# Square roots in the norms, x in quarters, and an earlier chain of decays in a streaming encoder trunk

## The diff under test

- The inverse roots (x's norm, head norms, key norms, kv norm, query norms) were `Exp(-0.5 * Ln(v))` on ScalarE and one Newton step on VectorE. Now ScalarE makes `Sqrt(v)`, and VectorE the reciprocal and the same Newton step.
- x is loaded in four quarters in place of a quarter, a quarter and a half, the large parts by SyncE between the first weight chunks (x0, chunk, x1, chunk, chunk, x2, chunk, x3), the small ends by ScalarE's queue. Four of its 16 column blocks are turned ahead of the first products (six before), and each product waits for its own block.
- The diagonals are made one step earlier on VectorE, and the product with them comes one chunk later on TensorE.
- In `rows_1` and `rows_2` the buffers `F`, `u`, `M` lie elsewhere. `rows_2` no longer waits for the stores of the pairs, `rows_1` waits for the gates and not for the last transposes. Some memsets (`set_pads`) move behind `rows_2`. Dummy `Exp`s are put ahead of and behind these rows.
- Head 0's values are split (`high_values`, `high_tails`, `low_values`) ahead of and beside the last chunk of that stage; GpSimd stores the last pairs first.
- In the attention layer, events of groups 2 and 3 move from steps 17, 17, 18, 20 to 17, 18, 19, 21.

```diff
-        def newton(dve, own, y, v, t):
+        def inverse_root(dve, own, y, root, v, t):
+            own.done(dve.reciprocal(y, root))
+            own.wait()
             own.done(dve.tensor_tensor(t, y, y, ALU.mult))
...
-        TURN0, BESIDE0 = range(0, 6), {0: range(6, 9), 1: range(9, 12), 2: range(12, 14), 3: range(14, 16)}
+        TURN0, BESIDE0 = range(0, 4), {0: range(4, 8), 1: range(8, 11), 2: range(11, 14), 3: range(14, 16)}
...
-                for n, j in enumerate(START):
-                    if n == 1:
-                        sp.wait_ge(x_in[0], 80)
-                    xm_load(Count(n), Count(0), j)
+                def x_load(b):
+                    part = slice(b * D // 4, (b + 1) * D // 4)
+                    sp.dma_start(x_tok[META:P, 0, part], i["x_prompt"][0, 0:112, part]).then_inc(x_in[b], 16)
+                    sp.dma_start(x_tok[:, 1, part], i["x_prompt"][0, 112:240, part]).then_inc(x_in[b], 16)
+                FIRST = ("x0", 0, "x1", 1, 2, "x2", 3, "x3")
...
                 def inverse_rms():
                     act.wait_ge(rms_dve, 2)
-                    own.done(act.activation(small[:, 3, :], small[:, 2, :], ACT.Ln))
-                    own.wait()
-                    act.activation(small[:, 4, :], small[:, 3, :], ACT.Exp, scale=-0.5).then_inc(rms_act, 1)
+                    act.activation(small[:, 3, :], small[:, 2, :], ACT.Sqrt).then_inc(rms_act, 1)
...
                     act.activation(row["l"][:, :], row["e"][:, :], ACT.Ln, bias=1.0).then_inc(g_act, 1)
+                    act.wait_ge(g_act, 2)
+                    act.activation(row["e"][:, 0:1], ones[0:HEADS, 0:1], ACT.Exp)
...
                     if j == 5:
+                        own.done(act.activation(row["l"][:, 0:1], ones[0:HEADS, 0:1], ACT.Exp))
                         by_token(h, (4, 5, 6, 7))
                     if j == 6:
                         rows_1()
+                        high_values(Count(0))
+                        high_tails(Count(0))
                     if j == 7:
                         rows_2()
...
-                    if n == 4:
+                    if n == 3:
                         mean_eps()
-                    if n == 5:
+                    if n == 4:
                         diagonals()
...
                 def rows_1():
-                    wait(dve, post_ready, 8 * HEADS)
+                    wait(dve, skip_stored, 16 * HEADS)
...
                 def rows_2():
-                    wait(dve, skip_stored, 16 * HEADS)
-                    wait(dve, pair_stored, 48 * HEADS)
+                    wait(dve, post_ready, 8 * HEADS)
+                    own.done(dve.memset(turned_rows[:, :], 0.0))
...
                     if j == 5:
                         rows_1()
-                        set_pads()
                     if j == 6:
                         rows_2()
                     if j == 7:
+                        low_values(Count(0))
                         take_z(n, 2, tile)
+                        set_pads()
...
-                    if n == 5:
+                    if n == 6:
                         pe.wait_ge(rms_dve, 3)
...
-        BESIDE = {0: {**QUERIES, **ATTEND}, 1: {**QUERIES, **ATTEND, 16: "q", 17: "r n", 18: "f", 20: "b"},
-                  2: {1: "K0 K1", 2: "K2 K3", **ATTEND, 16: "q", 17: "r n", 18: "f", 20: "b"},
+        BESIDE = {0: {**QUERIES, **ATTEND}, 1: {**QUERIES, **ATTEND, 16: "q", 17: "r", 18: "n", 19: "f", 21: "b"},
+                  2: {1: "K0 K1", 2: "K2 K3", **ATTEND, 16: "q", 17: "r", 18: "n", 19: "f", 21: "b"},
```

More of the change, by code:

```diff
@@ L196, in trunk @@
         SP0, SS0 = 480, 528
-        x_in = [sem(f"x_in{b}") for b in range(3)]
+        x_in = [sem(f"x_in{b}") for b in range(4)]
         gain_in, par_in = sem("gain_in"), sem("par_in")
@@ L302, in trunk @@
         pg = ExitStack()
-        under = sb("under", [P, 34192 // 4], F32, pg)
-        row = {name: sb(f"row_{name}", [HEADS, T], F32, pg) for name in
-               ("ig", "g", "abs", "e", "l", "lf", "F", "u", "M")}
+        under = sb("under", [P, 24064 // 4], F32, pg)
+        row = {name: sb(f"row_{name}", [HEADS, T], F32, pg) for name in ("ig", "g", "abs", "e", "l", "lf")}
+        under0 = sb("under0", [P, (34192 - 24064 - 6 * 1216) // 4], F32, pg)
+        row.update({name: sb(f"row_{name}", [HEADS, T], F32, pg) for name in ("F", "u", "M")})
         turned_rows = sb("turned_rows", [P, T], F32, pg)
         strip_rows = sb("strip_rows", [P, 2, STRIP], F32, pg)
-        under1 = sb("under1", [P, (14592 + 12288 - 9 * 1216 - 1216 - 768) // 4], F32, pg)
+        under1 = sb("under1", [P, (14592 + 12288 - 3 * 1216 - 1216 - 768) // 4], F32, pg)
         row["m"] = sb("row_m", [HEADS, T], F32, pg)
@@ L335, in trunk @@
          v_hi_made, vt_hi_made, v_lo_made, k_hi_made, kt_hi_made, k_lo_made, den_ready,
-         den_taken, n_ready, n_taken, var_ready, ln_made, exp_y, gated, hz_hi_made, hz_ready,
+         den_taken, n_ready, n_taken, var_ready, root_made, gated, hz_hi_made, hz_ready,
          head_set, pads_set) = (sem("m_" + n) for n in (
@@ L339, in trunk @@
              "v_hi_made", "vt_hi_made", "v_lo_made", "k_hi_made", "kt_hi_made", "k_lo_made",
-             "den_ready", "den_taken", "n_ready", "n_taken", "var_ready", "ln_made", "exp_y",
+             "den_ready", "den_taken", "n_ready", "n_taken", "var_ready", "root_made",
              "gated", "hz_hi_made", "hz_ready", "head_set", "pads_set"))
@@ L484, in _ @@
                 sp.dma_start(rows[0:16, 4, :], i["a_norm_g"].rearrange("a (m p) -> (a m) p", p=P)).then_inc(gain_in, 16)
-                for n, j in enumerate(START):
-                    if n == 1:
-                        sp.wait_ge(x_in[0], 80)
-                    xm_load(Count(n), Count(0), j)
+                def x_load(b):
[3 more added lines that the diff above has]
+                FIRST = ("x0", 0, "x1", 1, 2, "x2", 3, "x3")
+                for step in FIRST:
+                    if isinstance(step, str):
+                        x_load(int(step[1]))
+                    else:
+                        xm_load(Count(step), Count(0), START[step])
+                for n in range(SLOTS, 8):
+                    xm_load(Count(n), Count(0), START[n])
                 def turn(h):
@@ L581, in turn, with ends_load @@
                             high_gates(h, (0, 1))
[L583 to L586, removed]
+                def ends_load(b, part):
+                    for dst, src in ((x_tok[0:META, 0, part], i["meta_tokens"][:, part]),
                                      (x_tok[0:16, 2, part], i["x_prompt"][0, 240:256, part]),
@@ L589, in _ @@
                         act.dma_start(dst, src).then_inc(x_in[b], 16)
+                ends_load(0, slice(0, D // 4))
                 act.wait_ge(rms_dve, 1)
                 act.activation(sq_junk[:, 0:2], ones[:, 0:2], ACT.Copy)
+                act.wait_ge(x_in[0], 80)
+                ends_load(1, slice(D // 4, D))
                 own = Own(act, act_own)
@@ L602, in squares @@
                     if t == 0:
-                        for b in range(3):
-                            act.wait_ge(x_in[b], 80)
+                        for b, count in enumerate((80, 80, 32, 32)):
+                            act.wait_ge(x_in[b], count)
                     else:
@@ L615, in inverse_rms @@
                     act.wait_ge(rms_dve, 2)
-                    own.done(act.activation(small[:, 3, :], small[:, 2, :], ACT.Ln))
-                    own.wait()
-                    act.activation(small[:, 4, :], small[:, 3, :], ACT.Exp, scale=-0.5).then_inc(rms_act, 1)
+                    act.activation(small[:, 3, :], small[:, 2, :], ACT.Sqrt).then_inc(rms_act, 1)
+                act.wait_ge(par_taken, 1)
+                high_x(range(0, 2))
                 high_part(act, Count(0))
-                act.wait_ge(par_taken, 1)
-                high_x(range(0, 4))
-                high_x(range(4, 6))
+                high_x(range(2, 4))
                 high_part(act, Count(1))
@@ L647, in _, with high_values, high_tails @@
                     high_gates(h, (j - 8,))
+                def high_values(h):
+                    wait(act, kv_landed, (h + 1).times(KV_LOADS))
+                    wait(act, b_ready, h.times(USES))
+                    act.activation(v_hi[:, :, :], v_in[:, :, :].bitcast(F32), ACT.Copy).then_inc(v_hi_made, 1)
+                def high_tails(h):
+                    act.activation(vt[:, :, :], vt_in[:, :, :], ACT.Copy).then_inc(vt_hi_made, 1)
                 def rows_1():
@@ L687, in exps @@
                     ins.then_inc(exp_made, 1)
[L689 to L695, removed]
                 def high_keys(h):
@@ L727, in inverse_norm @@
                     wait(act, var_ready, h + 1)
-                    act.activation(st[:, 5, :], st[:, 4, :], ACT.Ln).then_inc(ln_made, 1)
-                    wait(act, ln_made, h + 1)
-                    act.activation(st[:, 6, :], st[:, 5, :], ACT.Exp, scale=-0.5).then_inc(exp_y, 1)
```

(79 more changed lines are left out.)

## The computation

```python
def rmsnorm(x, g):
    y = x * lax.rsqrt(jnp.mean(jnp.square(x), axis=-1, keepdims=True) + EPS)
    return y * g

def mlstm_layer(x, ...):
    xm, z = jnp.split(rmsnorm(x, norm_g) @ w_in, 2, axis=-1)
    xc = silu(causal_conv(xm))
    q, k, v = per-head products of xc, xc, xm
    gates = concat(q, k, v) @ w_gate + b_gate
    ig, lf = gates[..., :8], log_sigmoid(gates[..., 8:])
    # per head, F = cumsum(lf), u = ig - F, M = running max of u:
    #   P = (q k^T) * exp(u_s - M_t), h = P v / max(|sum P|, exp(-m))
    h = head_layernorm(h) + skip * xc
    return x + (h * silu(z)) @ w_out, new states

k = rmsnorm(kvf[:, :2048] per head, k_norm_g)          # shared keys
q = rmsnorm(q per head, q_norm_g)                      # queries of the attention layer
p = softmax(q k^T * d**-0.5 + f_q - f_k); y = x + ((p @ v) * silu(z)) @ w_out
```

## Where the time went without the edit

| what | value |
|---|---|
| time, median of 3 (lowest to highest) | 1792.06 us (1791.85 to 1792.77) |
| the profiled execution's own time | 1793.38 us |
| its span | 1791.6 us |
| TensorE matmuls busy | 1733.4 us, 97% |
| VectorE busy | 1095.4 us, 61% |
| ScalarE busy | 844.0 us, 47% |
| GpSimd busy | 293.1 us, 16% |
| mean granted clock of TensorE | 0.988 |

### Its profile

The page is one execution under the profiler, slowest core; times in us unless marked ns, Lnnn a source line. Parts: engine busy times, 40 slices in busy tenths (PEclk is TensorE's granted clock), DMA queues, the critical chain, the costliest instruction groups (busy, mean ns, idle before and its releaser), DMA issues. The chain is left out here.

```text
span 1791.6 us, 29731 instructions
## 1 busy us (share of the span) xinstructions
PE 1733.4 (97%) x11935; PEld 1656.9 (92%) x11935; DVE 1095.4 (61%) x2057; ACT 844.0 (47%) x1401; POOL 293.1 (16%) x571
## 2 busy tenths in 40 slices
PE   7899999999989999999999999999997999999998
PEld 6899999999978999999999989999997998999998
DVE  4777666766656766667666677545545545553655
ACT  4455455554653543435434344635454454435443
POOL 1101110111232232321323211022101000000000
PEclk9999999999999999999999999999998999999999
DMA  6456454565665675656656545365657454454423
GB/s 180 130 158 205 157 180 146 178 188 167 188 200 162 191 237 161 217 175 189 235 162 218 174 151 148 116 225 170 210 167 254 136 157 136 146 182 149 149 96 112
DMA packets 244073, 309.27 MB, mean 173 GB/s; under 512 B 14025, under 2 KB 219617, under 8 KB 243937
## 3 DMA queue, kind: packets, MB, share of 16 engines
q1 hardware_dynamic: 213264, 213.35, 39.0%
q0 software_dynamic: 29200, 91.23, 14.8%
q10 hardware_dynamic: 1472, 2.79, 0.7%
HBM read 260.53 MB, written 46.79 MB: 172 GB/s over the span
## 5 line engine op out<-in xcount | busy, mean ns | idle before, releaser
L157 DVE TENSOR_TENSOR w_lo<-raw,w_hi 128x1024 fp32r<-128x1024 f32 x400 | 485.9, 1221 | 369.2 <-ACT w_hi L152 367.3
L152 ACT ACTIVATE w_hi<-raw 128x1024 fp32r<-128x1024 f32 x400 | 413.0, 1054 | 117.4 <-PE acc L179 106.0
L177 PE MATMUL acc<-xg_hi,w_hi 128*128 128x304 f32 x1024 | 317.3, 310 | 0.9 <-issue 0.9
L179 PE MATMUL acc<-xg_hi,w_lo 128*128 128x304 f32 x1024 | 310.1, 303 | 0.0
L178 PE MATMUL acc<-xg_lo,w_hi 128*128 128x304 f32 x1024 | 310.0, 303 | 0.0
L104 POOL TENSOR_TENSOR cell<-cell 1x1 f32<-1x1 f32 x157 | 69.9, 445 | 1183.2 <-DVE xc_lo L870 306.2
L177 PEld LDWEIGHTS acc<-xg_hi,w_hi 128*128 128x128 f32 x1024 | 194.3, 190 | 3.6 <-issue 1.0
L178 PEld LDWEIGHTS acc<-xg_lo,w_hi 128*128 128x128 f32 x1024 | 194.9, 190 | 0.8
L179 PEld LDWEIGHTS acc<-xg_hi,w_lo 128*128 128x128 f32 x1024 | 194.3, 190 | 0.0
L177 PE MATMUL acc<-xb_hi,w_hi 128*128 128x288 f32 x512 | 157.6, 308 | 13.4 <-DVE xb_lo L2551 10.0
L177 PE MATMUL acc<-xk_hi,w_hi 128*128 128x304 f32 x512 | 157.7, 308 | 3.7 <-DVE xk_lo L2011 3.7
(11 more groups left out here) (545 smaller groups left out, 3742.7 us busy)
## 6 DMA issues: line engine op xcount, KB each, us to landing
raw<-in_a_w_in SPq DMA_DIRECT2D x128, 512.0 KB, 3.9
raw<-in_a_w_out SPq DMA_DIRECT2D x64, 512.0 KB, 4.5
raw<-in_w_kvf SPq DMA_DIRECT2D x64, 512.0 KB, 4.7
raw<-in_b_w_in SPq DMA_DIRECT2D x64, 512.0 KB, 4.2
raw<-in_b_w_out SPq DMA_DIRECT2D x32, 512.0 KB, 3.5
raw<-in_a_wq SPq DMA_DIRECT2D x16, 512.0 KB, 4.1
raw<-in_a_wk SPq DMA_DIRECT2D x16, 512.0 KB, 3.6
raw<-in_a_wv SPq DMA_DIRECT2D x16, 512.0 KB, 4.4
```

The source lines that it names most:

```text
L152: act.activation(w_hi[:, s, :, :], raw[:, s, :, :], ACT.Copy).then_inc(hi_made, 1)
L157: dve.tensor_tensor(w_lo[:, s, :, :], raw[:, s, :, :], w_hi[:, s, :, :].bitcast(F32), ALU.subtract).then_inc(lo_made, 1)
L177: pe.matmul(acc[b][:, 0:width], wh, x_hi[:, k0 + k, :], start=st, stop=False)
L179: mm = pe.matmul(acc[b][:, 0:width], wl, x_hi[:, k0 + k, :], start=False, stop=last and k == 3)
```

## Expected

TensorE was busy for 97% of the span, so only its idle stretches and the slow clock after them could give time. 8 + 3.5 + 7 + 7 + 1 = 26.5 us gave 1765.5, with new waits 1767 us, range 1756 to 1779.

## Timing with the edit

New time over old: 0.9862, so faster.

| what | before | after |
|---|---|---|
| median (lowest to highest, 4 runs each) | 1792.41 us (1791.85 to 1793.29) | 1768.7 us (1767.17 to 1768.97) |
| span of the profiled execution | 1791.6 us | 1766.7 us |
| TensorE matmuls busy, in as many instructions (11935) | 1733.4 us | 1726.1 us |
| mean granted clock | 0.988 | 0.993 |

The ratio is 0.9862 with a 95% interval of 0.985 to 0.9874: 23.7 us, or 1.4%, faster. The span fell by 24.9 us. Of these 58.2 - 40.6 = 17.6 us are idle time of TensorE (1791.6 - 1733.4 before, 1766.7 - 1726.1 after), and 1733.4 - 1726.1 = 7.3 us are busy time of the same matmuls, which now run less often at a low clock.

The account below looks back on a forecast made before the run.

Parts of the forecast that it names:

- Diagonals: TensorE's 6.3 us wait for `diag` and the slow clock after it: about 8 us back.
- Start: TensorE's 5.7 us wait for x: first quarter ahead of weights, products after four turns, gives 3 to 4 us.
- Rows of decays: `strip_rows` wait of 4.2 us vanishes, `P_hi` wait of 3.6 us shortens, memsets keep perhaps 2 us: 7 us gained.
- Queries: `w_lo` waits, 9.0 us in six: one load less in all four norms, later step for two: 7 us with clock.
- Other norms: Head norms and key norms: at most 2 us, entered in the sum as 1.
- The way to the slower side: ScalarE waits for head 0's values, x queues behind weights; TensorE starves twice by some 12 us: near 1797 us; slower 0.03.

## Looking back

### Why the prediction was right

The time of 1767 us forecast against 1768.7 us measured came from the four causes that were named, but the terms were not all of the right size, and one of them missed altogether. That the sum came so close was in part luck: the errors of the terms had opposite signs.

**Main cause.** TensorE was the bound, and the gain is idle time of TensorE at seven places (the diagonals, the rows of decays, the last head's norm and four query norms), with the slow clock behind some of them. Read from one trace of each kernel, three changes to the order of the work make 16.1 of the 24.9 us. Moving the diagonals gave 6.3 us: with that alone put back, TensorE waited 5.2 us for them again and the kernel took 1774.15 us. The stage of the rows of decays gave 5.4 us: with it alone put back, TensorE stopped twice again, for 8.4 us in all and not 4.5, and the kernel took 1773.61 us. The later step of two query norms gave 4.4 us: with that alone put back, 1772.54 us. The square roots by themselves gave some 5.6 us (2.6 at the last head's norm, 1.25 in each of query groups 0 and 1, 0.27 in each of groups 2 and 3): with the old `Ln` and `Exp` back, 1772.67 us. In all four the stops came back, so the causes are shown. Their sizes are rough: by the medians, each against runs of before on the same chip, the four cost 4.0, 3.4, 2.4 and 2.5 of the 23.7 us.

**Diagonals, forecast 8 us.** Right, in cause and, between the two traces, in size. From the sixth weight chunk (where after was 0.40 us behind) to the end of the start the lead grew to 7.58, so by 7.98 us: 6.3 us of wait and the rest from the clock, which had been 0.54 and 0.78 in the two windows behind the wait and now stays at 1.00. The place did most of it. With the diagonals in their old place and all the rest changed, the wait was only 1.1 us shorter than before the change.

**Start, forecast 3.5 us.** This step failed. "With the first quarter of x ahead of all weights and products after four turns in place of six, I estimate 3 to 4 us" holds for the first product, which began at 11.66 and not at 16.05 us. By the sixth chunk nothing was left of it: after was 0.40 us behind, and with the old start put back alone the kernel took 1769.24 us against 1768.7, level with it. The forecast stopped at the first product and did not follow the next transfers. Below is VectorE after, in that stretch:

```profile
12.56 0.98 DVE L818 SCALAR_TENSOR_TENSOR xg_lo<-xT,par,xg_hi 128x304 fp32r<-128x304 f32 x2 [0.23 <-ACT xg_hi L614]
17.74 1.23 DVE L157 TENSOR_TENSOR w_lo<-raw,w_hi 128x1024 fp32r<-128x1024 f32 x1 [4.20 <-ACT w_hi L152]
19.78 1.23 DVE L157 TENSOR_TENSOR w_lo<-raw,w_hi 128x1024 fp32r<-128x1024 f32 x1 [0.82 <-ACT w_hi L152]
20.93 0.85 DVE L813 COPY xT<-aux 128x304 f32<-128x304 f32 x2
```

The queues are busy (DMA share 1.08 from 15 to 20 us) and the second weight chunk's high part starts only at 16.65 us on ScalarE, after 3.68 us of waiting for its transfer. VectorE waits 4.20 us for it and 0.82 us for the third, and x's turned blocks are copied behind both, at 20.93 us. TensorE stood another 2.5 us for them, and its clock then read 0.82 and 0.84 from 20 to 30 us. What the clock does behind this stop differs from run to run. Here are two windows of 5 us each, of after and then of the run with only the diagonals put back, which has the same code up to there and the same stop of 2.5 us (the columns are those of the windows above, the clock is third from the end):

```profile
20.00:25.00 5.00, 3.55 (x19) 3.33 (x20) 4.50 (x9) 2.75 (x5) 0.00 (x0) 0.82 1.09 302
25.00:30.00 5.00, 5.00 (x29) 4.34 (x29) 3.49 (x6) 1.75 (x4) 0.00 (x0) 0.84 0.67 208
```

```profile
20.00:25.00 5.00, 4.20 (x29) 3.93 (x29) 4.18 (x10) 3.04 (x5) 0.00 (x0) 1.00 1.09 307
25.00:30.00 5.00, 5.00 (x35) 4.38 (x33) 3.57 (x7) 3.13 (x4) 0.00 (x0) 1.00 0.64 192
```

The second run stood 1.79 us ahead of after at the sixth chunk, so 1.4 us ahead of before; another run with this start stood 1.64 us behind after. With the blocks copied ahead of the third chunk, the wait of 2.5 us went, and 2.15 us of waiting for x's own second quarter appeared. So the order on VectorE, the transfers and the clock stand behind the early start; how much of it could be kept was not settled.

**Rows of decays, forecast 7 us.** The forecast let the wait for the strips vanish and the next one shorten, less 2 us for memsets. The first half was right, the second was not, and the size was 2 us too high: 5.1 us between the two traces, 5.4 us with the stage put back (3.9 us against the run that was slowest here with the new stage). The wait for `strip_rows` (4.2 us) went as forecast. The wait for `P_hi` was forecast to shrink from 3.6 us and grew to 4.5 us. The forecast counted a loss for memsets moved onto VectorE. They were on VectorE before as well (at 510.08 us) and only run later now, and they cost nothing, since VectorE waited after them for a transfer. The values split ahead did shorten the chain from `Dm` to the last part of `P_hi`, from 536.84 - 528.57 = 8.3 us to 524.16 - 517.44 = 6.7 us. What grew was a trip through memory ahead of it. ScalarE and VectorE, first before, then after:

```profile
523.66 0.29 ACTq L665 DMA_DIRECT2D decay_scratch<-spread  x1
...
525.31 0.34 ACTq L774 DMA_DIRECT2D a_row<-decay_scratch  x1
```

```profile
528.57 0.48 DVE L1065 TENSOR_TENSOR Dm<-negM,mask 128x304 f32<-128x304 f32 x1 [0.66 <-DMA a_row<-decay_scratch]
```

```profile
509.72 0.28 ACTq L692 DMA_DIRECT2D decay_scratch<-spread  x1
...
512.63 0.35 ACTq L795 DMA_DIRECT2D a_row<-decay_scratch  x1
```

```profile
517.44 0.48 DVE L1092 TENSOR_TENSOR Dm<-negM,mask 128x304 f32<-128x304 f32 x1 [0.84 <-DMA a_row<-decay_scratch]
```

The row of decays goes out to memory and comes back to all partitions. From its store to `Dm` this took 517.44 - 509.72 = 7.7 us after, and 528.57 - 523.66 = 4.9 us before. The chain of rows had moved 13.9 us forward (523.66 to 509.72), `Dm` only 11.1 us. The longer trip belongs to the new stage: it took 7.6 to 8.1 us in all six runs that have it, and 4.7 us with the stage put back. Ahead of it the stores of the last head's keys and values ran, with a DMA share of 0.99 to 1.03 from 504 to 508 us; that they are what delayed the trip is argued from this overlap and was not tested alone.

**Queries, forecast 7 us.** Right in kind, too low: 9.5 us (1.24 + 1.27 + 3.53 + 3.44). The split was forecast correctly, a load less for all four and the step for two. What was undersized is the term for the stops of groups 2 and 3 with the clock behind them. Before, each stop of 2.77 us there was followed by a clock of about 0.8 for two windows of 4 us; groups 0 and 1 showed a full clock around their stops. With the step alone put back, TensorE stopped for 1.25 and 0.89 us in each of the two groups at a full clock, and each lost 2.2 us; with the switch alone put back each lost 0.27 us. So about 1 us of the 3.5 us of each group came only with both, which fits the slow clock behind the longer stop. The Trainium skill, "ScalarE: Activation LUTs", section "What ACT_TABLE_LOAD costs", gives about 1283 ns for the load and another 1380 ns for a drain, 2.66 us for a switch. The trace agrees on the load (1.28 us), but with the switch put back groups 0 and 1 lost only 1.25 us each, so the drain did not show here.

**Other norms, forecast "at most 2 us" and counted as 1.** Undersized: 2.66 us at the last head's norm, and nothing at the seven others, where TensorE did not wait. The stop for `hn` fell from 1.97 to 0.68 us, and the clock, which had read 0.59 behind it, stayed at 1.00. First before, then after:

```profile
PE aux L1426 <- DVE hn L1141: 2.0, 1, 2.0
```

```profile
1060.00:1064.00 4.00, 4.00 (x19) 3.83 (x18) 3.93 (x8) 0.00 (x0) 0.00 (x0) 0.59 0.42 129
```

```profile
1046.00:1050.00 4.00, 4.00 (x29) 3.73 (x27) 3.93 (x8) 0.00 (x0) 0.00 (x0) 1.00 0.42 128
```

**The way to the slower side, 1797 us.** It had ScalarE wait for head 0's values, and x and weights land late behind each other, at some 12 us for each place. It did not come about at head 0's values: ScalarE split them at 504.59 without an idle gap. At the start its condition came true in part, with ScalarE waiting 3.68 us for the second chunk, and the term that had been counted as gain came to nothing. No run shows a loss of 12 us.

The errors nearly cancelled: against the sum of 26.5 us stand -3.9 at the start, -1.9 at the decays, +2.5 at the queries and +1.7 at the last norm, which makes the 24.9 us of the spans; the forecast had set 1.5 us of its sum aside for new waits. With stages that scatter by 1 to 1.8 us between runs of the same code, the single differences are not to be read closer than that.

### What to carry to other kernels

When the bound engine stands for a short side chain, first ask what is queued ahead of the chain and what it holds up behind it: moving the work by one step gave 6.3 us for the diagonals and 2.2 us for each of two query groups, while a shorter chain in the old place gave 1.25 us in each of the two other groups. Count the clock behind each stop with the stop, as a range, since it differs between runs. And a head start at the beginning is only worth what the next transfers let pass: follow the data for the next five chunks before booking it, and follow every trip through memory on the chain at the load that the queues will then have.

### What the runs showed of the hardware

The clock behind one and the same stop differs from run to run. After the wait for `P_hi`, the kernel after and the run with only the query steps put back, which have the same code up to there, had these windows of 4 us (matmul busy time and count, then weight loads, VectorE, ScalarE and GpSimd, then the clock, the DMA share and GB/s):

```profile
524.00:528.00 4.00, 3.23 (x9) 2.67 (x10) 3.94 (x7) 3.98 (x6) 1.47 (x3) 0.62 0.82 232
528.00:532.00 4.00, 4.00 (x18) 3.00 (x18) 1.72 (x2) 3.60 (x4) 3.12 (x7) 0.95 0.67 212
```

```profile
524.00:528.00 4.00, 3.43 (x9) 2.89 (x10) 3.96 (x6) 3.97 (x7) 1.27 (x3) 0.50 0.90 236
528.00:532.00 4.00, 4.00 (x16) 3.35 (x16) 1.52 (x2) 3.41 (x3) 3.12 (x7) 0.73 0.65 209
```

The kernel after was 1.0 us further on because of it. Of the five other runs with this code, two (the old roots, the diagonals put back) kept pace with after, and three lost 0.7 to 1.2 us behind the stop. At the shared keys a wait of 0.60 us in after was followed by a clock of 0.62, while in the run with the steps put back, where the wait was 0.16 us, the clock stayed at 1.00; in that stretch after lost 1.67 us against before and 1.56 us against that run. Up to query group 0 it gained 1.76 us: 0.54 us is a shorter wait for `xb_lo` (9.97 to 9.43 us), and most of the rest is the clock behind it, which read 0.52 from 4 to 8 us after the first `xb_lo` before the change and 0.86 after it. The Trainium skill, "TensorE: Matmul & The Clock Gate", "Part 1: The HAM clock gate", says of a kernel's first matmuls that how many of them run at the slow clock varies from run to run of the same kernel. The traces show the same behind a stop in the middle: 18 and 16 matmuls in the second windows above. So a stage of one trace carries 1 to 1.6 us that no edit made. The start carries as much: with the same code up to there, the runs stood between 1.79 us ahead of after and 1.64 us behind it at the sixth chunk.
